# Causal masks of the prompt attention's score columns: from TensorE products to a VectorE minimum

### Which function is being tuned?

```python
def masked_softmax(s, mask):
    s = jnp.where(mask, s.astype(jnp.float32), -jnp.inf)
    m = jnp.max(s, axis=-1, keepdims=True)
    ...
    e = jnp.exp(s - m)
    d = jnp.sum(e, axis=-1, keepdims=True)
    return e / jnp.where(d > 0, d, 1.0)
...
    mask = kpos <= qpos[None, :, None, None]
    sc = jnp.einsum('bqhd,bqjsd->bqhjs', q, kg) * ATTN_SCALE
    p2 = masked_softmax(sc.reshape(b, c, h, k * l), mask.reshape(b, c, 1, k * l))
    o_sel = jnp.einsum('bqhjs,bqjsd->bqhd', p2.reshape(sc.shape).astype(q.dtype), vg)
```

### Which lines change?

The 96 mask products of the 24 `sel`, `win` and `moba` columns are left out. Above the diagonal `PT` then holds exponentials of unmasked scores, which may be large or infinite. A new step `cut`, 2.2 units of the list's time behind the scores of its column, has VectorE take the minimum of the first 128 queries' block of both heads and a tile that is 3e38 where the key may be seen and 0 elsewhere. The value products of such a column wait for the cut instead of the exponential. The tile takes the place of the column masks in the same constant. Two semaphores of another step are merged into one, which frees one for the cut.

```diff
+LIM = M_COL // 2
+def cuts(n):
+    return sum(c[0] != "cmp" for c in COLS[:n + 1])
...
+CUT_AT = 2.2
...
         if n < NC:
             cols.append((at_, ("cq", n)))
+            cols.append((at_ + CUT_AT, ("cut", n)))
...
-        stat_mm, comb_sub, comb_exp, wb_done, back_mm = (
+        stat_mm, comb, wb_done, back_mm = (
...
-                    mm(out[e], pick[half, r:r + 1].to_broadcast([HD, keys]), shift[half, lo:T], start=False, stop=False, skip_group_check=True)
+                    last = mm(out[e], pick[half, r:r + 1].to_broadcast([HD, keys]), shift[half, lo:T], start=False, stop=(kind != "cmp"),
+                              skip_group_check=True)
...
-                else:
-                    for k in range(2):
-                        for e in range(2):
-                            half = slice(HD * e, HD * e + HD)
-                            last = mm(out[e][:, k * HD:(k + 1) * HD], masks[half, M_COL + k * P:M_COL + (k + 1) * P],
-                                      masks[half, M_ID:M_ID + HD], start=False, stop=True, skip_group_check=True)
                 last.then_inc(cq_done, 1)
 
             def pv(n):
 
                 kind, t, j = COLS[n]
-                pe.wait_ge(cexp_done, n + 1)
+                if kind == "cmp":
+                    pe.wait_ge(cexp_done, n + 1)
+                else:
+                    pe.wait_ge(ccut_done, cuts(n))
...
+                elif kind == "cut" and COLS[n][0] != "cmp":
+
+                    dve.wait_ge(cexp_done, n + 1)
+                    diag = PT[:, n % 2, :, 0:P]
+                    tt(diag, diag, spread_at(mask_words[:, LIM:LIM + P], 1, 2), ALU.min).then_inc(ccut_done, 1)
...
-    masks += [np.where(q_ <= HD * k + h_, 0.0, NEG) for k in range(2)]
+    masks += [np.zeros((HD, P)) for k in range(2)]
...
+    mask_words[:, LIM:LIM + P] = np.where(p_[:, None] <= q_, 3e38, 0.0)
```

More of the change, by code:

```diff
@@ L627, in build @@
         shift_low = sem("shift_low_done")
+        ccut_done = sem("ccut_done")
         pool_d, pool_mm = sem("pool_d"), sem("pool_mm")
@@ L636, in build @@
             sem("ms_mm"), sem("mmax"), sem("mt_mm"), sem("mp_mm"), sem("om_done"))
-        stat_mm, comb_sub, comb_exp, wb_done, back_mm = (
-            sem("stat_mm"), sem("comb_sub"), sem("comb_exp"), sem("wb_done"), sem("back_mm"))
+        stat_mm, comb, wb_done, back_mm = (
+            sem("stat_mm"), sem("comb_sub_then_exp"), sem("wb_done"), sem("back_mm"))
         pscaled, st_mm, spv_mm, md_done, mpv_mm, fin_o, fin_mm = (
@@ L1446, in _ @@
                 elif kind == "combe" and n == 0:
-                    act.wait_ge(comb_sub, 1)
+                    act.wait_ge(comb, 1)
                     fn(sm[:, 0:NGATE], zs[:, 0, 0:NGATE], ACT.Tanh, scale=0.5)
                     fn(eb[:, 2, :, 0:33], eb[:, 2, :, 0:33], ACT.Exp)
-                    fn(eb[:, 2, :, 50:55], eb[:, 2, :, 50:55], ACT.Exp).then_inc(comb_exp, 1)
+                    fn(eb[:, 2, :, 50:55], eb[:, 2, :, 50:55], ACT.Exp).then_inc(comb, 1)
                 elif kind == "combe" and n == 1:
-                    act.wait_ge(comb_sub, 2)
-                    fn(eb[:, 2, :, 33:50], eb[:, 2, :, 33:50], ACT.Exp).then_inc(comb_exp, 1)
+                    act.wait_ge(comb, 3)
+                    fn(eb[:, 2, :, 33:50], eb[:, 2, :, 33:50], ACT.Exp).then_inc(comb, 1)
                 elif kind == "backa":
@@ L1966, in _ @@
                             last = tt(E[:, :, lo:hi], spread(MN[:, br, :], hi - lo), NM[:, :, lo:hi], ALU.subtract)
-                        last.then_inc(comb_sub, 1)
+                        last.then_inc(comb, 1)
                     elif n == 1:
                         if kind == "comba":
-                            dve.wait_ge(comb_exp, 1)
+                            dve.wait_ge(comb, 2)
                             ts(sm[:, 0:NGATE], sm[:, 0:NGATE], 0.5, 0.5, ALU.mult, ALU.add)
                         else:
-                            dve.wait_ge(comb_exp, 2)
+                            dve.wait_ge(comb, 4)
                         for br, (lo, hi) in parts:
```

### What did one profiled run look like?

One profiled execution on the slowest core, in us unless ns is written; L12 is line 12 of the kernel. 1 busy time (PEld: TensorE's weight loads), 2 busy tenths in 40 slices (PEclk: granted clock), 3 DMA queues, 4 the chain that ended last, 5 costly groups with the idle time before them and its releaser, 6 DMA issues.

```text
span 757.8 us, 17347 instructions
## 1 busy us (share of the span) xinstructions
PE 734.4 (97%) x6904; PEld 657.6 (87%) x6904; DVE 429.3 (57%) x741; ACT 284.9 (38%) x559; POOL 210.2 (28%) x284
## 2 busy tenths in 40 slices
PE   9999999799999899999999999999999999999997
PEld 8999988687665455599999999999999999999996
DVE  4878994646665543358765566334553345536365
ACT  5222334345665222524534444112431233323125
POOL 0000576013336760006457611001110011100433
PEclk9999999999999999999999999999999999999999
DMA  9656799585888942431432232332333222325002
GB/s 336 184 156 176 204 296 284 213 296 175 278 303 301 299 127 90 142 112 56 174 106 84 84 111 89 116 104 73 96 98 97 84 85 84 112 84 168 1 15 101
DMA packets 63980, 113.49 MB, mean 150 GB/s; under 512 B 17017, under 2 KB 36218, under 8 KB 63226
## 3 DMA queue, kind: packets, MB, share of 16 engines
q1 hardware_dynamic: 57370, 95.58, 39.7%
q0 software_dynamic: 6528, 16.78, 6.4%
HBM read 107.90 MB, written 6.52 MB: 151 GB/s over the span
## 4 chain that ended last, share of the span: by engine, by line
PE 80%; DVE 7%; issue 4%; SPq 4%; ACT 3%; DMA 1%; POOL 0%; ACTq 0%; DVEq 0%
PE psum L849 57%; PE psum L868 4%; PE psum L876 4%; PE psum L924 2%; SPq L759 2%; PE psum L1152 2%; PE psum L989 2%; PE psum L955 1%; PE psum L1140 1%; DMA wgate<-in_w_gate 1%; DVE wL L1690 1%; PE psum L1188 1%; DVE oxL L2119 1%; PE psum L1205 1%; PE psum L1092 1%
## 5 line engine op out<-in xcount | busy, mean ns | idle before, releaser
L1690 DVE TENSOR_TENSOR wL<-raw,wH 128x1024 fp32r<-128x1024 f32 (+1 forms) x85 | 107.1, 1261 | 87.2 <-ACT wH L1313 87.2
L1313 ACT ACTIVATE wH<-raw 128x1024 fp32r<-128x1024 f32 (+1 forms) x87 | 88.8, 1021 | 103.0 <-PE psum L849 100.6
L849 PE MATMUL psum<-oxH,wH 128*128 128x260 f32 (+1 forms) x512 | 105.0, 286 | 0.7 <-DVE oxL L2119 0.5
L849 PE MATMUL psum<-oxH,wL 128*128 128x260 f32 (+1 forms) x512 | 103.9, 284 | 0.0
L849 PE MATMUL psum<-oxL,wH 128*128 128x260 f32 (+1 forms) x512 | 103.4, 283 | 0.0
L1652 POOL TENSOR_TENSOR hsq<-relu 128x520 f32<-128x520 f32 x32 | 33.8, 1055 | 217.9 <-ACT relu L1493 217.9
L849 PE MATMUL psum<-opH,wH 128*128 128x260 f32 x400 | 85.8, 296 | 2.5 <-DVE wL L1690 1.4
L849 PEld LDWEIGHTS psum<-oxH,wH 128*128 128x128 f32 x512 | 79.5, 189 | 2.5 <-issue 1.7
L849 PE MATMUL psum<-opH,wL 128*128 128x260 f32 x400 | 80.3, 282 | 0.0
L849 PE MATMUL psum<-opL,wH 128*128 128x260 f32 x400 | 80.3, 282 | 0.0
L849 PEld LDWEIGHTS psum<-oxL,wH 128*128 128x128 f32 x512 | 79.9, 190 | 0.0
(11 more groups left out here) (418 smaller groups left out, 1311.1 us busy)
## 6 DMA issues: line engine op xcount, KB each, us to landing
raw<-in_panels SPq DMA_DIRECT2D x88, 512.0 KB, 3.5
nsa_ring<-in_nsa_pages SPq DMA_DIRECT2D x128, 96.0 KB, 2.3
moba_hi<-in_moba_pages SPq DMA_DIRECT2D x24, 256.0 KB, 5.2
moba_lo<-in_moba_pages SPq DMA_DIRECT2D x24, 256.0 KB, 4.2
moba_hole<-in_moba_pages SPq DMA_DIRECT2D x16, 256.0 KB, 4.8
moba_hi<-in_moba_pages POOLq DMA_DIRECT2D x16, 256.0 KB, 5.8
moba_lo<-in_moba_pages POOLq DMA_DIRECT2D x16, 256.0 KB, 5.4
moba_ring<-in_moba_pages POOLq DMA_DIRECT2D x12, 256.0 KB, 5.3
```

Of the source, the lines that this page charges most:

```text
L849: last = mm(out[:, hf, 0:cols], w, x[:, k, hf * HALF:hf * HALF + cols], start=(t == 0 and j == 0), stop=(t == KT - 1 and j == 2))
L1313: fn(wtiles(0, n).rearrange("p a b -> p (a b)")[:, cols], raw[:, n % NRAW, cols], ACT.Copy).then_inc(h_done, 1)
L1690: tt(wtiles(1, n).rearrange("p a b -> p (a b)")[:, cols], raw[:, n % NRAW, cols], wtiles(0, n).rearrange("p a b -> p (a b)")[:, cols].bitc ...
```

### How long did it take before?

| | before |
|---|---|
| median of 3 runs | 762.71 us (762.65 to 763.18) |
| profiled execution, its own time | 759.45 us |
| its span | 757.8 us |
| TensorE matmul busy | 734.4 us (97%) |
| VectorE busy | 429.3 us (57%) |
| ScalarE busy | 284.9 us (38%) |
| PE's share of the chain that ended last | 80% |

### What was predicted before the run?

The prediction took TensorE's work in order of issue to set the pace from about 240 to 320 us, but not everywhere. Its terms, -2.0 + 0.4 + 2.1 = +0.5 us, gave 763.2 us, range 760.4 to 765.0 us.

### Faster or slower?

New time over old: 1.0035, so close to no change.

The changed kernel took 764.72 us (median of 15 runs, 761.42 to 768.12); before took 762.65 us beside it (15 runs, 759.62 to 765.06). The ratio is 1.0035, with a 95% interval of 1.002 to 1.005: 2.1 us more by the medians, and slower by between 1.5 and 3.8 us.

What follows compares the result with a forecast made beforehand.

Steps and rivals of the forecast that it cites:

- The saving: Between 268 and 312 us, twelve masked columns without their mask products save 0.17 us each on TensorE, 2.0 us.
- The columns ahead of the page: Before 268 us, where TensorE idles 1.07 us for a page of keys, eight masked columns' saving is lost to transfers.
- the minimum hidden in mid-stage: Mid-stage value products come over 2 us behind the exponentials, so the minimum on VectorE hides, save some 0.4 us.
- The tail: At the end of prompt attention the minimum doesn't hide but queues behind the mixer's subtractions on VectorE: 2.1 us lost.
- the minimum of the next-to-last column: Queues behind tile 6's subtraction, which awaits the last column's scores; ends near 321.4, where value products started at 319.29: 2.1 us.
- The third-last column: Its minimum queues behind a subtraction ending about 318.66, so its value products start at 319.1 and not 317.93.
- estimated at 0.35 us: Length of one added minimum on VectorE for 256 columns, from the 520-column subtraction at 0.70 us.
- The middle: In mid-stage, where VectorE's chains for the sample group set the pace, the minimum costs some 0.4 us.

### Why the forecast of no change was wrong

**The cause of the outcome.** The forecast added 2.0 us saved, 0.4 us lost in the middle and 2.1 us lost at the end, and came to no change (+0.5 us). Measured were 2.1 us more. By the medians the removal of the mask products takes only 0.3 us off, and the new minimum on VectorE costs 2.5 us, 2.0 of them at the end of prompt attention, where it stands in line behind the mixer's subtractions. With the minimum left out the kernel took 762.23 us, within 0.9984 to 1.0013 of before; with it 764.72 us. The stretch from the scores of column 21, the fifth from the end, to the first product of the output projection takes 9.23 and 9.29 us in two profiles of before, 9.16 without the minimum, 11.32 with it, and 9.90 where the last four minima stand ahead of the subtractions. Moved there, they brought the kernel from 764.72 to 763.29 us, and from 765.64 to 762.95 us in a second pair, where one minimum in the middle was moved in both kernels.

**The saving was mis-sized, and this is the step that failed.** The prediction took 0.17 us for each column's mask products, from the start of the first to the start of what follows, and 2.0 us for twelve columns. But what leaves the engine is the difference of two distances. Timelines of the same column, before and then changed:

```profile
285.13 0.80 PE L959 MATMUL psum<-shift,pick 64*128 64x512 f32 x2
285.76 0.24 PE L968 MATMUL psum<-mask_words 64*128 64x64 bf16 x4
285.94 0.33 PE L1190 MATMUL psum<-cst,Pwin 128*128 128x128 f32 x1
```

```profile
289.53 0.79 PE L968 MATMUL psum<-shift,pick 64*128 64x512 f32 x2
290.26 0.33 PE L1197 MATMUL psum<-cst,Pwin 128*128 128x128 f32 x1
```

From the shift products to the window's product it is 0.81 us with the mask products and 0.73 us without them: 0.08 us, half of the 0.17. The mask products themselves start 0.63 us behind the shift products, but the window's product doesn't start before 0.73 us even where nothing stands between. So 0.10 us of the mask products' time lay in a gap that remains. The Trainium skill's page "TensorEngine Tiling (Array Packing)", section "Key Properties", says that changing the tiling mode drains the engine. Shift and mask products use 64 rows and the next product 128, so a change of mode stands there with and without the mask products; the 0.73 us against 0.63 agree with that rule, but no run here changed the mode alone.

Twelve columns at 0.08 us are 1.0 us, and the whole removal gave 0.3 us by the medians and 1.2 us at most by the interval, in place of the 2.0 us.

**The columns ahead of the page gave nothing, as predicted.** The prediction gave no saving to the eight masked columns before about 268 us, where TensorE waits for pages of keys. Without mask products and minimum the waits for pages there sum to 2.43 us, against 1.49 and 2.06 in two profiles of before: what was saved was waited for. With one minimum moved away there, a wait of 1.80 us for it turned into 2.17 us more of waiting for the page (0.81 to 2.98), and the time didn't fall (765.64 us against 764.72). The prediction also had the minimum hidden in mid-stage; two of these columns' value products waited for it, 0.66 and 1.80 us. And the stretch from the first scores to the page products took 32.56 us in the changed kernel and 31.21 and 31.78 before, with 33.00 where the minimum was left out. No run settles what made the pages later in the kernels that were altered; the forecast had nothing for it.

**The tail was predicted right.** The prediction put 2.1 us on the stretch behind column 21's scores, with the minimum of the next-to-last column behind the mixer's subtraction of tile 6, which itself waits for the last column's scores. The profiles have that order and 2.03 us. The third-last column was to lose 1.2 us: its value products start 7.98 us behind column 21's scores, where it was 6.90 before, so 1.08 us later. The minimum was estimated at 0.35 us and took 0.416, a fifth more. The Trainium skill's page "VectorE: DVE Perf Modes", section "The TRN2 errata — SBUF-src ops pay a fixed extra latency per instruction", has (N + 151) / 0.96 ns for an fp32 add of two tensors. Taken for the minimum with N = 256, that is an estimate of 424 ns; the trace agrees, with 402 to 425 ns.

**The middle was predicted right for the minimum, and a fall of the clock came on top.** With mask products and minimum both in place, the stretch from the page products at 271 us to column 21's scores took 43.55 us, 0.4 us above before's 43.15, which is the term of the sum. It stands where the prediction put it, behind VectorE's chains for the sample group: a product of this group waited 0.26 us for VectorE before and 0.67 us in the changed kernel.

```profile
282.26 0.33 PE L1190 MATMUL psum<-cst,Pwin 128*128 128x128 f32 x1 [0.26 <-DVE eb L1914]
```

```profile
286.66 0.33 PE L1197 MATMUL psum<-cst,Pwin 128*128 128x128 f32 x1 [0.67 <-DVE eb L1926]
```

In the changed kernel the stretch took 44.48 us. From the page products to the value products of the second compressed column it is 3.44 us in both profiles of before and 4.94 or 4.95 us in the changed kernel and in all three with minima moved: 1.5 us, with a granted clock of 0.54 to 0.75 in the lowest 4 us there. In the changed kernel TensorE had been busy 2.20 of 4 us ahead of the fall. This was in no term of the forecast. The Trainium skill's page "TensorE: Matmul & The Clock Gate", section "What's actually happening", says that the clock is either 1.2 or 2.4 GHz by how busy the engine has lately been. The scores' 2.08 us against 1.13 agree with the two levels. For the second part the traces give no plain picture: TensorE was busy 2.01 of 4 us (256 to 260 us) in the second profile of before and 2.28 of 4 us (264 to 268 us) with mask products and minimum both in place, and the clock stayed at 1.00 behind both.

**What the clock hides.** The time of a launch goes with its mean granted clock, whatever the kernel. Medians in us of the launches with a recorded clock, with their number:

| mean granted clock | before | minimum left out | changed |
|---|---|---|---|
| 0.995 and more | 761.78 (20) | 759.99 (3) | 763.43 (4) |
| 0.992 to 0.994 | 762.86 (21) | 762.69 (4) | 764.72 (7) |
| 0.991 and less | 764.40 (5) | 762.64 (5) | 767.07 (4) |

One straight line through the launches of all kernels, some 0.5 us for each 0.001 of clock, gives an estimate for each at a clock of 0.993: 762.9 us before, 761.7 with the minimum left out, 765.2 changed, 766.6 with mask products and minimum both in place. By this estimate the removal is worth 1.2 to 1.4 us, which fits the 1.0 us from the traces better than the 0.3 us of the medians does. The minimum then costs 3.5 us, 1 us more than the forecast's 0.4 and 2.1. The saving was too large in the forecast by either count; by this one the minimum's cost was also too small, and the stretch ahead of the pages is the only one with a difference left for it (0.8 us, cause open, as said above).

**What stays open.** The five profiles of kernels without mask products (one of them without the minimum) all have a fall of the clock between 260 and 276 us, and the three with mask products (before twice, and products with minimum) have none there. But the mean clock over all runs doesn't follow: 0.994 before, 0.993 changed, 0.992 without minimum, and 0.991 with products and minimum, where four of seven launches had 0.989. Whether the mask products hold the clock up by themselves wasn't settled, and a single profile doesn't tell what the median pays for the clock. Two profiles, one of before and one of the changed kernel, start the stage at the same time and end 4.1 us apart, 1.5 us of it from this fall; the medians are only 2.1 us apart, about what the tail gives.

### What carries over to other kernels?

Price an instruction that is to go by the distance from its predecessor to its successor with and without it, not by its own start-to-start distance: about half of the 0.17 us was a gap that remained. Work moved to an engine with 43% idle time still costs its place in that engine's line; read, for each wait that it brings, what stands ahead of it there, above all in the last steps before a stage ends, where no other work covers it. Where transfers set the pace, a wait that is removed comes back under the transfer's name, so measure the stretch and not the wait. And where the time follows the clock of a launch, compare launches of the same clock before a difference of 1 us is explained.

### What did the runs show of the hardware that was not expected?

Four bf16 products of 64 columns cost TensorE 0.08 us between fp32 products of 64 rows and fp32 products of 128 rows, though each is recorded with 0.19 us and the group of four with 0.24 us. And in the changed kernel 1.5 us were lost to the lower clock behind a stretch in which TensorE was busy 2.20 of 4 us, with no single wait above 1.80 us, while about as little work (2.01 and 2.28 of 4 us) left the clock at 1.00 in two other profiles.
